# Rotary rows packed by DMA, gates first, values last, in a hybrid decoder step

**Profile.** How to read it: one execution, slowest core, us unless ns; L and a number is a source line. 1 busy time by engine, 2 the same in 40 slices (tenths; PEclk the granted TensorE clock), 3 DMA queues, 4 the chain that set the end, 5 groups by cost and what they waited for, 6 DMA issues and landing times.

```text
span 763.7 us, 14920 instructions
## 1 busy us (share of the span) xinstructions
PE 738.2 (97%) x6227; PEld 695.6 (91%) x6227; DVE 466.6 (61%) x689; ACT 249.9 (33%) x457; POOL 316.8 (41%) x130
## 2 busy tenths in 40 slices
PE   8999999999999998999999999999999999999993
PEld 6999999888888765699999999999999999999992
DVE  5999989788859788822485344800036777633136
ACT  6422422234557787742433222100002122210021
POOL 1100000123201022004426577677676786686674
PEclk9999999999999999999999999999999999999997
DMA  9523330365733961102313212332212223223103
GB/s 358 183 108 111 124 113 16 99 215 188 255 111 104 314 19 56 56 2 78 144 56 136 86 59 107 138 141 106 110 60 107 88 77 110 83 83 110 56 1 112
DMA packets 25043, 85.51 MB, mean 112 GB/s; under 512 B 7217, under 2 KB 12897, under 8 KB 17761
## 3 DMA queue, kind: packets, MB, share of 16 engines
q1 hardware_dynamic: 17760, 62.13, 24.5%
q0 software_dynamic: 3456, 16.78, 6.5%
q10 hardware_dynamic: 3776, 5.89, 2.1%
HBM read 80.51 MB, written 8.47 MB: 116 GB/s over the span
## 4 chain that ended last, share of the span: by engine, by line
PE 88%; DVE 5%; ACT 3%; issue 1%; DMA 1%; SPq 0%; DVEq 0%; ACTq 0%
PE PA L1559 28%; PE PB L1559 28%; PE PB L1882 5%; PE PB L1570 2%; PE PA L1570 2%; PE PR L1985 2%; PE PR L1734 2%; PE PS L1755 1%; DVE smx L1365 1%; DMA wraw<-wblk_dram 1%; PE PS L2022 1%; ACT Pb L805 1%; PE PS L1959 1%; PE PA L1719 1%; PE PR L1661 1%
## 5 line engine op out<-in xcount | busy, mean ns | idle before, releaser
L440 POOL TENSOR_TENSOR wH<-wraw,zero 128x2048 fp32r<-128x2048 f32 x29 | 105.3, 3631 | 110.5 <-PE PB L1559 87.0
L443 POOL TENSOR_TENSOR wL<-wraw,wH 128x2048 fp32r<-128x2048 f32 x29 | 139.6, 4812 | 2.3
L1461 DVE TENSOR_TENSOR hL<-h,hH 128x520 f32 (+1 forms) x32 | 64.6, 2022 | 47.1 <-ACT hH L906 47.1
L904 ACT ACTIVATE h<-rl 128x520 f32<-128x520 f32 x32 | 20.4, 638 | 209.3 <-DVE rl L1456 208.6
L1022 DVE SCALAR_TENSOR_TENSOR yC<-uP,vec,yC 128x512 f32<-128x512 f32 (+1 forms) x135 | 84.2, 683 | 0.1
L1559 PE MATMUL PA<-hL,wH 128*128 128x260 f32 x240 | 67.7, 282 | 0.0
L1559 PE MATMUL PB<-hL,wH 128*128 128x260 f32 x240 | 67.7, 282 | 0.0
L1559 PE MATMUL PA<-hH,wL 128*128 128x260 f32 x240 | 67.7, 282 | 0.0
L1559 PE MATMUL PA<-hH,wH 128*128 128x260 f32 x240 | 67.7, 282 | 0.0
L1559 PE MATMUL PB<-hH,wH 128*128 128x260 f32 x240 | 67.7, 282 | 0.0
L1559 PE MATMUL PB<-hH,wL 128*128 128x260 f32 x240 | 67.7, 282 | 0.0
(11 more groups left out here) (517 smaller groups left out, 2276.9 us busy)
## 6 DMA issues: line engine op xcount, KB each, us to landing
wraw<-wblk_dram SPq DMA_DIRECT2D x46, 1024.0 KB, 4.8
xT<-x_fm_dram SPq DMA_DIRECT2D x4, 520.0 KB, 5.2
xT<-x_fm_dram SPq DMA_DIRECT2D x1, 2080.0 KB, 12.9
y_fm_dram<-xT SPq DMA_DIRECT2D x8, 260.0 KB
rkw<-cwk_dram SPq DMA_DIRECT2D x8, 256.0 KB, 2.6
s_win_dram<-cwk_dram ACTq DMA_DIRECT2D x1, 2044.0 KB
s_win_dram<-cwv_dram ACTq DMA_DIRECT2D x1, 2044.0 KB
p_rows_dram<-ktok ACTq DMA_DIRECT2D x4, 256.0 KB, 3.2
```

Source lines behind the costliest of these rows:

```text
L440: pool.tensor_tensor(wH[1 - s][:, :], wraw[s][:, :], zero[:, :].broadcast_to([P, BW]), ALU.add)\
L443: pool.tensor_tensor(wL[1 - s][:, :], wraw[s][:, :], wH[1 - s][:, :].bitcast(F32), ALU.subtract)\
L904: act.activation(h2[c % 2][:, :], rl[c % 2][:, :], ACT.Square).then_inc(s_h2, 1)
L1461: dve.tensor_tensor(lo, h2[c % 2][:, :], hi.bitcast(F32), ALU.subtract).then_inc(s_hl, 1)
```

**Starting point.**

| what | before |
|---|---|
| median of 3 runs | 766.68 us (766.35 to 767.5) |
| the profiled execution | 765.54 us |
| its span | 763.7 us |
| mean granted TensorE clock | 0.994 |
| busy: TensorE, VectorE, GpSimd, ScalarE | 738.2, 466.6, 316.8, 249.9 us |
| share of TensorE in the chain that ended last | 88% |

**Reference program.**

```python
def rope(x, pos):
    ...
    x1, x2 = xf[..., :half], xf[..., half:]
    rot = jnp.concatenate([x1 * cos - x2 * sin, x2 * cos + x1 * sin], -1).astype(x.dtype)
    return jnp.concatenate([rot, x[..., ROT_DIM:]], -1)

def mixer_in(x, pos, g_pre, w_in):
    z = rms_norm(x, g_pre) @ w_in
    u = z[..., :CONV_CH] * jax.nn.sigmoid(z[..., CONV_CH:c0])
    q = rope(z[..., c0:c1].reshape(B, T, N_HEADS, HEAD_DIM), pos)...
    kv = z[..., c1:c2].reshape(B, T, 6, N_KV, HEAD_DIM)
    gates = jax.nn.sigmoid(z[..., c2:].astype(jnp.float32)).reshape(B, T, 3, N_KV, GQA_R)
    return (u, q, rope(kv[:, :, 0], pos), kv[:, :, 1], rope(kv[:, :, 2], pos), kv[:, :, 3],
            rope(kv[:, :, 4], pos), kv[:, :, 5], gates)

def compress(rows, w1, b1, w2, pe):
    ...
    h = jax.nn.gelu(first[:, :-1] + second[:, 1:] + bias)
    return jnp.einsum('bngh,hd->bngd', h, w2)
```

**Change tried.** The key, value and query projections run in the order keys (0, 2, 4), queries (6 to 9), values (1, 3, 5); their weights are loaded as two half blocks in pieces of 128 columns. The rotary rows of all three key tiles, and later of all four query tiles, are moved by DMA into one packed tile (and their partners into a second), rotated there with two products and a sum, and moved back; the permutation matmuls go. The half swap of the prompt's compression is done by DMA too. Gates are computed ahead of the first projection group, unsplit, on the input before its norm, and are scaled afterwards. At the end of the projections the prompt's values are compressed before its keys, the first chunks of the sample's compression are turned ahead of both, and the prompt's scores move into the first unit. Buffers are laid out anew.

```diff
...
+ZC = (0, 2, 4, 6, 7, 8, 9, 1, 3, 5)
+ZPOS = {c: p for p, c in enumerate(ZC)}
+TURN = {6: (0,), 7: (2,), 8: (4, 1), 9: (3,)}
+TURNS = [0, 2, 4, 1, 3, 5]
...
-        inproj = [("sg", [P, T], F32), ("zr0", [P, T], F32), ("zr1", [P, T], F32), ("zr2", [P, T], F32),
-                  ("t1", [P, T], F32), ("t2", [P, T], F32), ("kf0", [P, T], F32), ("kf1", [P, T], F32),
-                  ("ktok", [P, 4, QT + 1, P], F32), ("gT", [24, T], F32),
-                  ("wg", [P, KT * 24], F32), ("wgH", [P, KT * 24], F32R), ("wgL", [P, KT * 24], F32R),
-                  ("XP", [P, 2, 8, 68], F32)]
+        inproj = [("kf", [P, 4, T], F32), ("zr0", [P, T], F32), ("sw1", [P, TP], F32), ("XP", [P, 2, 8, 68], F32),
+                  ("zr1", [P, T], F32), ("zr2", [P, T], F32), ("ktok", [P, 4, QT + 1, P], F32),
+                  ("ropeX", [P, T], F32), ("ropeY", [P, T], F32), ("t1", [P, T], F32), ("t2", [P, T], F32),
+                  ("sg", [P, T], F32), ("gT", [P, T], F32),
+                  ("wg", [P, KT * 24], F32), ("wgs", [P, KT * 24 + 8], F32), ("gsel", [P, 24], F32)]
...
+        ROPE_PARTS = [(half, g) for half in range(2) for g in range(G)]
+        def packed(t_, half, g):
+            return t_[half * HD + g * 32:half * HD + (g + 1) * 32, :]
+        def rotary(t_, half, g):
+            return t_[g * HD + half * 8:g * HD + half * 8 + 8, :, :]
...
+            def load_pair(b):
+                dst = wraw[b % 2][:, :].rearrange("p (k c n) -> p k c n", k=KT, c=2)
+                for h, sm in ((0, s_half[b % 2]), (1, s_raw[b % 2])):
+                    c = ZC[2 * (b - B_IN - 4) + h]
+                    src = A_wblk[B_IN + 4 + c // 2].rearrange("p (k c n) -> p k c n", k=KT, c=2)
+                    sp.dma_start(dst[:, :, h, :], src[:, :, c % 2, :]).then_inc(sm, 16)
+            def rows_in(t_):
+                for half, g in ROPE_PARTS:
+                    sp.dma_start(packed(ropeX, half, g), rotary(t_, half, g)).then_inc(s_rx, 16)
+                for half, g in ROPE_PARTS:
+                    sp.dma_start(packed(ropeY, half, g), rotary(t_, 1 - half, g)).then_inc(s_ry, 16)
+            def rows_out(t_):
+                for half, g in ROPE_PARTS:
+                    sp.dma_start(rotary(t_, half, g), packed(ropeX, half, g)).then_inc(s_ro, 16)
+            def swap(dst, src, kv):
+                for h in range(2):
+                    sp.dma_start(dst[h * HD:(h + 1) * HD, 0:TP], src[(1 - h) * HD:(2 - h) * HD, 0:TP])\
+                        .then_inc(s_sw[kv], 16)
...
-                sp.dma_start(wraw[b % 2][:, :], A_wblk[b]).then_inc(s_raw[b % 2], 16)
+                if B_IN + 4 <= b < B_PK:
+                    load_pair(b)
+                else:
+                    sp.dma_start(wraw[b % 2][:, :], A_wblk[b]).then_inc(s_raw[b % 2], 16)
+                if b == 4:
+                    for tab, c0 in ((cosP, C_COS), (sinP, C_SIN)):
+                        for half, g in ROPE_PARTS:
+                            sp.dma_start(packed(tab, half, g),
+                                         A["consts"][0:8, c0:c0 + T].unsqueeze(1).broadcast_to([8, 4, T]))\
+                                .then_inc(s_tab, 16)
+                if b == 10:
+                    sp.wait_ge(s_z, 3)
+                    rows_in(kf)
+                if b == 11:
+                    sp.wait_ge(s_rp, 3)
+                    rows_out(kf)
+                    sp.wait_ge(s_ro, 64)
+                    sp.wait_ge(s_u, 3 * CT)
+                    swap(sg, kf[:, 0, :], 0)
+            sp.wait_ge(s_z, 7)
+            rows_in(qT)
+            sp.wait_ge(s_z, ZPOS[1] + 1)
+            swap(sw1, zr[0], 1)
+            sp.wait_ge(s_rp, 6)
+            rows_out(qT)
...
-            sp.wait_ge(s_gmm, 1)
+            sp.wait_ge(s_grp, N_Z)
...
+            pool.memset(wgs[:, KT * 24:KT * 24 + 8], 0.0).then_inc(s_wgs, 1)
+            pool.wait_ge(s_wg, 16)
+            pool.tensor_tensor(wgs[:, 0:KT * 24].rearrange("p (k c) -> p k c", k=KT),
+                               wg[:, :].rearrange("p (k c) -> p k c", k=KT),
+                               vec[:, V_GPRE:V_GPRE + KT].unsqueeze(2).broadcast_to([P, KT, 24]), ALU.mult)\
+                .then_inc(s_wgs, 1)
             pool.wait_ge(s_idx, 2)
             gather(0)
             gather(1)
-            pool.wait_ge(s_wg, 16)
-            pool.tensor_copy(wgH[:, :], wg[:, :]).then_inc(s_wgs, 1)
-            pool.wait_ge(s_wgs, 1)
-            pool.tensor_tensor(wgL[:, :], wg[:, :], wgH[:, :].bitcast(F32), ALU.subtract).then_inc(s_wgs, 1)
-            pool.wait_ge(s_gmm, 1)
+            pool.wait_ge(s_gt, 1)
+            pool.wait_ge(s_rinv, 1)
+            pool.tensor_tensor(gT[:, :], gT[:, :], rb[:, :], ALU.mult).then_inc(s_gts, 1)
+            pool.wait_ge(s_grp, N_Z)
...
+            act.wait_ge(s_gmm, 1)
+            act.activation(gT[:, :].rearrange("p (a b) -> p a b", a=2), PA[:, :, 0:HT], ACT.Copy).then_inc(s_gt, 1)
             block_hi(B_IN + 1)
...
+            act.wait_ge(s_kst, KTOK_STORES)
+            act.wait_ge(s_ro, 128)
+            x_evac(0, 0)
+            x_evac(0, 1)
+            for n, kv in enumerate((1, 0)):
+                act.wait_ge(s_bias, n + 1)
+                act.activation(hcp[:, kv, :], PA[:, kv, 0:64], ACT.Gelu_apprx_tanh, bias=biasc[:, kv:kv + 1])\
+                    .then_inc(s_hg, 1)
+            tok_evac(5)
+            x_evac(0, 2)
+            x_evac(0, 3)
+            store_tok(3)
+            store_tok(5)
...
-            def rope(z):
-                j = nrope[0]
-                nrope[0] += 1
-                dve.wait_ge(s_z, z + 1)
-                if j >= 1:
-                    dve.wait_ge(s_rope, j)
-                dve.tensor_tensor(t1[:, :], zr[z % 3][:, :], C(C_COS, T), ALU.mult).then_inc(s_t1, 1)
-                dve.wait_ge(s_rot, j + 1)
-                dve.tensor_tensor(t2[:, :].rearrange("p (a b) -> p a b", a=2), PR[:, :, 0:HT],
-                                  C(C_SIN, T).rearrange("p (a b) -> p a b", a=2), ALU.mult).then_inc(s_rot2, 1)
-                dve.wait_ge(s_t1, j + 1)
-                dve.wait_ge(s_rot2, j + 1)
-                if j < 3:
-                    if j == 2:
-                        dve.wait_ge(s_tok, 1)
-                        dve.wait_ge(s_xp, 8)
-                    dst = kf[j % 2][:, :]
-                else:
-                    dst = qT[:, j - 3, :]
-                dve.tensor_tensor(dst, t1[:, :], t2[:, :], ALU.add).then_inc(s_rope, 1)
+            def rope(pack):
+                dve.wait_ge(s_neg, 1)
+                dve.wait_ge(s_rx, 64 * (pack + 1))
+                dve.tensor_tensor(t1[:, :], ropeX[:, :], cosP[:, :], ALU.mult).then_inc(s_rp, 1)
+                dve.wait_ge(s_ry, 64 * (pack + 1))
+                dve.tensor_tensor(t2[:, :], ropeY[:, :], sinP[:, :], ALU.mult).then_inc(s_rp, 1)
+                dve.wait_ge(s_rp, 3 * pack + 2)
+                dve.tensor_tensor(ropeX[:, :], t1[:, :], t2[:, :], ALU.add).then_inc(s_rp, 1)
...
                     if z < 9:
+                        if n % 2 == 1:
+                            block_lo((n + 7) // 2)
+                        conv(CT - 1, 2)
+                        if z == 3:
+                            rope(0)
+                        if z == 7:
+                            rope(1)
                         conv(CT - 1, 5)
...
+            bias(1, 1)
+            dve.wait_ge(s_split, SPLITS(B_PV))
+            x_lo(0, 0)
+            x_lo(0, 1)
+            bias(2, 0)
+            for X in (XH, XL):
+                dve.memset(X[:, :, 2048:XU].bitcast(U32), 0).then_inc(s_pad, 1)
+            tok_evac_s(5)
+            x_lo(0, 2)
+            x_lo(0, 3)
+            dve.wait_ge(s_pm, 2)
...
-            def rot(z, j):
-                pe.wait_ge(s_z, z + 1)
-                if j == 0:
-                    pe.wait_ge(s_cst, 32)
...
+            def gates():
+                pe.wait_ge(s_wgs, 2)
+                for i in range(4):
+                    pe.wait_ge(s_x[i], 16)
+                for k0 in (0, 4):
+                    for hf in range(2):
+                        for j in range(4):
+                            k = k0 + j
+                            mm = pe.matmul(PA[32 * j:32 * j + 32, hf, 0:HT], wgs[:, k * 24:k * 24 + 32],
+                                           xT[:, k, hf * HT:(hf + 1) * HT], start=(k0 == 0), stop=(k0 == 4),
+                                           skip_group_check=True)
+                mm.then_inc(s_gmm, 1)
+            def turn_gates():
+                pe.wait_ge(s_gts, 1)
+                pe.wait_ge(s_gsel, 1)
+                pe.wait_ge(s_u, 3)
+                for t in range(QT):
+                    pe.matmul(PS[:, 0, t * 24:(t + 1) * 24], gT[:, t * P:(t + 1) * P], gsel[:, :],
+                              start=True, stop=True)
+                pe.matmul(PS[0:NS, 0, 96:120], gT[:, TP:T], gsel[:, :], start=True, stop=True).then_inc(s_gtt, 1)
+            gates()
...
-                if z >= 1 and ROPE[z - 1]:
```

(234 more changed lines are left out.)

124 lines of the change are left out of this document (50 added, 74 removed).

**Predicted.** TensorE was taken to set the time: 6.2 (rotations) + 1.7 (swap) + 5.7 (old gates) - 2.1 (new gates) + 1.5 (order) = 13.0 us saved, so 753.7 us. Predicted 753.5 us, range 748.5 to 758.0.

**Effect.** The edit saved 1.1% of the run time.

| | before | after, first set | after, second set |
|---|---|---|---|
| median | 766.59 us (4 runs) | 757.98 us (4 runs, 755.63 to 760.52) | 755.34 us (5 runs, 754.35 to 757.14) |
| ratio to the kernel before on the same chip | | 0.9886 (0.985 to 0.9923) | 0.9846 (0.9832 to 0.986) |
| the profiled execution, its span | 765.54, 763.7 us | 759.16, 757.4 us | 757.14, 755.3 us |
| mean granted TensorE clock in it | 0.994 | 0.990 | 0.989 |

The first set's median is just inside the top of the forecast range, 758.0 us. Where no set is named, "after" is the first.

What follows compares the result with a forecast made beforehand.

Steps and rivals of the forecast that it cites:

- the seven rotations: Rotary permutation matmuls on TensorE: seven of 0.88 us leave it, counted as 6.2 us removed.
- the half swap: Swap of the prompt halves on TensorE, ahead of the prompt's compression: leaves it, counted as 1.72 us removed.
- the old gates: The 48 gate matmuls on TensorE: they leave it, counted as 5.70 us removed.
- The new gates: 16 gate matmuls in four column strips, ahead of the first projection group: estimated to add 2.1 us, all counted.
- What the order gives back: TensorE's waits before the first compression unit, covered by prompt work in its new place: 1.5 us counted as gain.
- a wait of 1.6 us on the rounded remainder: TensorE's wait placed before the first compression unit; the prompt's compression was to hide it.
- turning the gates only changes place: Turning the gates to token rows on TensorE was taken only to move, with no time added or removed.
- VectorE was freed: On VectorE, seven rotations become two, which was said to free it for the convolution; no time counted.
- The rotary round trip: Rotary rows moved over DMA: two to three 5.75 us groups of time for keys, about as much for queries.
- half-block loads: Weight loads in short pieces: more than one pair of groups of slack, against 4.8 us for a whole block.
- What it feared most: Late query rows on SyncE's queue stop TensorE before compression; loads stall five pairs about 3 us each: 769 us; slower given 0.05.

Runs made afterwards that it cites:

- the filled wait: The changed kernel with four 256-column matmuls, product unused, put into TensorE's wait ahead of the sample's third turn; 755.85 us, ratio 0.9863.

**Why the prediction was right, and which term was not.**

The main cause of the gain is work that left TensorE in a stage that it paces. With matmuls of the size of the seven rotations and of the half swap put back, on a variant whose eight-row token copies run on ScalarE, the projections took 117.84 in place of 109.91 us, 7.93 us more, where 7 x 0.88 + 1.72 = 7.9 us were counted, and the kernel took 761.4 in place of 755.3 us. With 48 matmuls of the old gates' size put back on the changed kernel, where 5.7 us were counted, the projections took 4.8 us more and the kernel 761.4 us, beside 755.3 us unaltered. Those two are the 13.6 us that were counted as removed; put back, they cost 12.1 us by medians.

That the first set fell inside the forecast range was in part luck: its median of 757.98 us is 4.5 us over the forecast of 753.5 us (748.5 to 758.0 us) and 0.02 us under the top of the range. What was off is the gain counted for the order.

**The new gates: mis-sized only a little.** The prediction took the 16 new gate matmuls at 2.1 us, all on the path. They took 1.96 us, and the first projection started 1.8 us later (13.81 after 11.99 us), 1.6 us in a second set. A rotation's two matmuls of the same 260 columns took 0.88 us, so sixteen in sequence would be 7.0 us; in four strips they cost 3.6 times less. The Trainium skill (TensorEngine Tiling, Theoretical Speedup) gives up to four-fold for a small dimension of at most 32; the trace agrees, with 3.6.

**What the order gives back: wrong, sign included.** The prediction counted a gain of 1.5 us, mainly from a wait of 1.6 us on the rounded remainder that it placed ahead of the first compression unit. The row that it read sums the first 330 us and says nothing of the place: the wait lies between 220 and 245 us, before as after, and the change never touched it. In its stead the new order made waits: 0.7 and 1.2 us for token rows and 1.9 us for the remainder in the first profiled execution, 0.7, 0.7 and 0.8 us in the second. The prediction also held that turning the gates only changes place; as a product it took 1.04 us in place of 0.38 us, 0.7 us more.

The account at the first attention scores: 13.6 us removed, less 1.8 us (first set) or 1.6 us (second) for the new gates and 0.7 us for their turning, is 11.1 and 11.3 us. The lead over the kernel before was 7.3 us in the first set (246.16 less 238.86) and 10.6 us in the second (246.16 less 235.54), so the order cost 3.8 and 0.7 us. Its waits explain most of that: 3.8 us of new ones in the first set and 2.2 us in the second, less 1.8 us that it ended (0.5 us for the compressed keys, 1.3 us for turned keys), leave 2.0 and 0.4 us. In the first set the clock of 0.57 from 138 to 142 us comes on top: from the end of the wait for the remainder to the first key scores it took 14.00 us (137.02 to 151.02), in the second 12.52 us (135.17 to 147.69), 1.5 us less. Some 0.3 us stay unexplained in either.

**The cause of the waits: VectorE's order, and loads in the way of stores.** The prediction held that VectorE was freed. It was, by fifteen products and sums, but the convolution took the room: seven taps take 4.7 us of each 5.75 us group, a weight split 2.3 us of every second one, the query rotation 2.0 us of one. An eight-row copy that is queued behind them came at 125.2 us for rows turned by 118.9 us. The key stores behind it then met the window and gather loads. With those copies on ScalarE the last key store was issued at 119.98 in place of 126.95 us and of the 3.8 us of waits 0.6 were left; the first attention scores came at 234.09 us, a lead of 12.1 us. There 13.6 us removed less 2.2 us for the new gates and 0.7 us for their turning is 10.8 us by unrounded figures, so the order gives 1.3 us back, near the 1.5 us counted, but from the two waits that it ended (1.8 us) less the 0.6 us left, not from the wait that was named. With the loads held back instead, the copies as late as before, the store landed in under 2.0 us in place of 5.56, and the wait of 1.9 us was gone. The Trainium skill (DMA: Bandwidth & Descriptors, Issuing engines are not separate DMA queues) says that DMAs of the scalar, sync and gpsimd engines run on the same 16 engines and interleave; the trace agrees, with these 5.56 and 2.0 us.

**The rotary round trip: right.** The prediction held that the rows moved out and back by DMA would be in time. No wait on the rotated rows is booked on TensorE, and half-block loads landed in 4.9 us against 4.8 us for a whole block. What it feared most, query rows coming back late and loads stalling (769 us by its count), did not occur; what came late was the key stores.

**What stays open.** The two sets of the unaltered kernel differ by 2.6 us in their medians (757.98 and 755.34 us). Two of the first set's four executions agree with the second set at the same mean granted clock: 755.63 beside 755.35 us at 0.991, 756.8 beside 757.14 us at 0.989. The other two, 759.16 us at 0.990 and 760.52 us at 0.987, set the medians apart. The first of these is the profiled one. Its profile has the longer waits and a clock of 0.57 from 138 to 142 us, right behind 1.9 us of idling; where that wait is shorter the clock holds there. But no run brought the fall back or took it away by itself, so that the idling causes it is argued, not shown. Nor is it shown what makes GpSimd's gathers go out at different times.

That the copies on ScalarE make the kernel faster does not show in the medians, 755.32 against 755.34 us. At the same mean granted clock its executions are 1.1 to 1.8 us shorter than those of the unaltered second set: 753.25 against 754.35 and 754.74 us at 0.995, 753.89 against 755.35 us at 0.991, 755.32 to 755.59 against 757.14 us at 0.989. That fits its lead at the first attention scores, greater by 1.45 us, and three of its five executions ran at 0.989 and only one of the other five. But executions of one kernel at one clock lie as far apart elsewhere (761.34 and 763.45 us at 0.990 with the gate matmuls put back), so the gain is not shown.

**What to carry to other kernels.**

On an engine that is busy almost without a break, what its removed instructions took is a sound sum (7.93 us for 7.9 counted in one stage, 4.8 us for 5.7 in the other); what a new order gives back is not, and a wait counted into it has to be looked up in its own stretch, since a total over a long window has no place. When work moves off the path, see what now stands behind it in another engine's order: a 0.3 us copy queued behind 6 us of splitting, convolution and rotation held up stores, a buffer and then TensorE. Where stores must land before a buffer is reused, issue them before a burst of loads starts, or let the loads wait; here either brought the first attention scores forward, by 0.7 to 4.8 us, and neither shows in the medians beside the second set.

**What the runs showed of the hardware that was not expected.**

The granted clock falls to half, or some way towards it, for some microseconds near 250 us in some executions and not in others, in a stretch of short matmuls that no change here touches: in six of the eight profiles, not in that of the kernel before and not in that of the one with the filled wait. The unaltered kernel of the second set and the one with the filled wait, from 246 to 254 us (windows as above; first the unaltered, then the filled):

```profile
246.00:250.00 4.00, 4.00 (x23) 3.93 (x23) 1.68 (x8) 4.00 (x22) 0.00 (x0) 0.61 1.06 448
250.00:254.00 4.00, 4.00 (x22) 2.92 (x21) 1.53 (x5) 1.15 (x3) 0.00 (x0) 0.54 0.97 377
```

```profile
246.00:250.00 4.00, 3.87 (x34) 3.69 (x36) 1.68 (x6) 4.00 (x23) 0.00 (x0) 1.00 1.04 435
250.00:254.00 4.00, 3.13 (x30) 2.60 (x30) 3.93 (x13) 2.95 (x11) 0.00 (x0) 1.00 0.96 390
```

From the first attention scores to TensorE's end the first took 743.76 - 235.54 = 508.22 us, the second 741.78 - 236.11 = 505.67 us, and the kernel before, whose clock held there, 505.60 us. So the same instructions cost 2.55 us more, which is as much as separates the runs of one set, and more than any single wait of TensorE spoken of here. The kernel before has this spread too, beside the run with the copies on ScalarE from 765.45 us at a mean granted clock of 0.994 to 768.22 us at 0.989; where its clock fell in the longer executions no trace shows. An indirect gather took GpSimd 4.69 us to issue in the first set and 5.73 us in the second while the key stores were under way, and 0.99 and 1.21 us in the kernel with the copies on ScalarE, whose stores had been issued before; with the gathers held until the stores had landed it was 1.25 and 0.94 us. Why is not known. The first set, then the copies on ScalarE:

```profile
126.46 4.69 POOL L548 DMA_INDIRECT rks<-pool_ks_dram,idx  x1 [0.30 <-issue]
```

```profile
124.34 1.21 POOL L548 DMA_INDIRECT rks<-pool_ks_dram,idx  x1 [90.71 <-PE PB L1631]
125.85 0.99 POOL L548 DMA_INDIRECT rks<-pool_ks_dram,idx  x1 [0.31 <-issue]
```

Moving eight partitions of a tile to 32 others by DMA took SyncE 0.85 us an issue (3.41 us for four), against 0.33 us for a whole weight block and 0.65 us (the median of ten) for a half block in short pieces.
